# Projection stage of a two-layer hybrid model: scaling and convolution in pieces, transposes and Fourier groups in another order

## The edit

In layer 0 the scaling of block 1 goes from before the first tile to around tiles 0 and 1, half before and half after tile 1's head scaling, and that of block 2 goes behind tile 2's. In layer 1 the scaling of block 2 is halved in the same way, one half behind tile 1's head scaling and one behind tile 2's. Each convolution is cut into four parts, which VectorE runs between tiles 4 to 11, with a second buffer `cvb1`; its SiLU moves with it. The transposes of the cached keys come after the first two side groups. The Fourier groups u 0 and u 1 are run before the last transposes instead of in the attention's units 0 and 1; u 2 to 5 come one unit earlier, in units 1 to 4. The body of `fill` becomes the method `pe_fill` and is otherwise the same; it is left out of the diff, as are its calls.

```diff
@@ -69,7 +69,7 @@
 
 
 
-FILL_A = [(n, "u", n) for n in range(6)] + [
+FILL_A = [(-1, "u", 0), (-1, "u", 1)] + [(n - 1, "u", n) for n in range(2, 6)] + [
     (6, "ab", 0), (7, "ab", 1), (7, "tr", 0), (8, "ab", 2), (9, "ab", 3), (10, "ab", 4), (11, "ab", 5), (11, "tr", 1),
     (13, "ab", 6), (14, "d256", 0), (15, "ab", 7), (16, "d256", 1), (17, "ada", 4), (18, "ab", 8), (19, "ab", 9), (20, "ab", 10),
     (21, "ab", 11), (24, "d1k", 0), (27, "d1k", 1), (30, "d1k", 2), (33, "ny", 0), (37, "d1k", 3)]
@@ -116,8 +116,9 @@
 
 EXT_T = [2 * t + 2 for t in range(12)]
 
-CONV_T = {4: [0], 6: [1], 8: [2], 10: [3]}
-SILU_T = {5: [0], 7: [1], 9: [2], 11: [3]}
+CONV_T = {4: [(0, 0), (0, 1)], 5: [(0, 2), (0, 3), (1, 0)], 6: [(1, 1), (1, 2)], 7: [(1, 3), (2, 0)], 8: [(2, 1), (2, 2)],
+          9: [(2, 3), (3, 0)], 10: [(3, 1), (3, 2)], 11: [(3, 3)]}
+SILU_T = {6: [0], 8: [1], 10: [2], 11: [3]}
 
 
 FILLS = _fills()
@@ -257,7 +258,7 @@
 
             with contextlib.ExitStack() as sub:
                 self.pre = [sb(sub, "pre%d" % i, [128, T], F32) for i in range(2)]
-                self.cvb = sb(sub, "cvb", [128, T], F32)
+                self.cvb = [sb(sub, "cvb0", [128, T], F32)]
             with contextlib.ExitStack() as sub:
                 self.PT = [sb(sub, "PT%d" % i, [128, 2, 512], BF16) for i in range(4)]
                 self.atok = [sb(sub, "atok%d" % i, [128, 4, 512], BF16) for i in range(2)]
@@ -271,6 +272,8 @@
             with contextlib.ExitStack() as sub:
                 self.pre.append(sb(sub, "pre2", [128, T], F32))
             self.t1 = sb(ph, "t1", [64, TR], F32)
+            with contextlib.ExitStack() as sub:
+                self.cvb.append(sb(sub, "cvb1", [128, T], F32))
             self.Agt = sb(ph, "Agt", [64, TR], F32)
             self.ABt += [sb(ph, "ABt%d" % t, [128, 512], BF16) for t in range(2, 7)]
         self.xT = sb(st, "xT", [128, 8, T], F32)
@@ -893,23 +896,25 @@
         for t in range(TILES):
             if t + 1 < TILES:
                 project(t + 1)
+            for e in range(EXT_T[t - 1] if t else 0, EXT_T[t]):
+                extra(e)
             if t == 0:
 
                 pe.wait_ge(self.n_rt, 6 * l + 2)
                 k_transposes(0)
-            for e in range(EXT_T[t - 1] if t else 0, EXT_T[t]):
-                extra(e)
             if t >= 2 and t % 2 == 0:
                 q_transposes(t // 2 - 1)
                 k_transposes(t // 2)
+
+        pe.wait_ge(self.e_ev, 24 * (l + 1))
+        self.pe_fill(pe, l, "u", 0)
+        self.pe_fill(pe, l, "u", 1)
         q_transposes(5)
         k_transposes(6)
 
     def pe_attention(self, pe, l):
         banks = self.banks
         it0, un0 = len(AITEMS) * l, NU * l
-        wfu = self.w_view(("wvf", l), 512)
-
         def scores(u):
 
             i, j = UNITS[u]
...
@@ -1361,8 +1368,8 @@
         act.activation(out=self.hT[:, k, block * 512:(block + 1) * 512], in_=self.ntmp[k % 2][:], func=AF.Identity,
                        scale=self.mod(l, j, sname, k), bias=self.mod(l, j, shname, k)).then_inc(self.n_hT, 1)
 
-    def act_norm1(self, act, l, nt):
-        for k in range(8):
+    def act_norm1(self, act, l, nt, k0=0, k1=8):
+        for k in range(k0, k1):
             self.act_affine(act, 2 * l, nt, k)
 
     def act_qkv(self, act, l):
@@ -1417,7 +1424,6 @@
             self.act_norm1(act, l, 0)
             rsqrt(1)
             rsqrt(2)
-            self.act_norm1(act, l, 1)
         else:
 
             rsqrt(2)
@@ -1425,17 +1431,24 @@
         for c in range(2):
             act.copy(out=self.Vaug[:, 4 + c, :, 0:64], in_=self.vcs[:, c, :].rearrange("p (h d) -> p h d", d=64))
         first(0)
-        self.act_norm1(act, l, 2)
+        if l == 0:
+            self.act_norm1(act, l, 1, 0, 4)
         for t in range(TILES):
             if t + 1 < TILES:
                 first(t + 1)
-            for e in range(EXT_T[t - 1] if t else 0, EXT_T[t]):
+            for n, e in enumerate(range(EXT_T[t - 1] if t else 0, EXT_T[t])):
                 extra(e)
+                if t == 0 and l == 0:
+                    self.act_norm1(act, l, 1, 4 + 2 * n, 6 + 2 * n)
+                elif t == 1 and l == 0:
+                    self.act_norm1(act, l, 2, 4 * n, 4 * n + 4)
+                elif t < 2:
+                    self.act_norm1(act, l, 2, 4 * t + 2 * n, 4 * t + 2 * n + 2)
             if t >= 2 and t % 2 == 0:
                 self.act_qT(act, l, t // 2 - 1)
             for c in SILU_T.get(t, []):
                 act.wait_ge(self.c_cv, 4 * l + c + 1)
-                act.activation(out=self.qkmT[:, c, :], in_=self.cvb[:], func=AF.Silu).then_inc(self.c_si, 1)
+                act.activation(out=self.qkmT[:, c, :], in_=self.cvb[c % 2][:], func=AF.Silu).then_inc(self.c_si, 1)
         self.act_qT(act, l, 5)
 
     def act_qT(self, act, l, n):
@@ -1643,8 +1656,8 @@
         dve.tensor_tensor(out=self.ntmp[k % 2][:], in0=self.xT[:, k, block * 512:(block + 1) * 512], in1=self.nrs[nt][:],
                           op=ALU.mult).then_inc(self.n_tm, 1)
 
-    def dve_norm1(self, dve, l, nt):
-        for k in range(8):
+    def dve_norm1(self, dve, l, nt, k0=0, k1=8):
+        for k in range(k0, k1):
             self.dve_scale(dve, 2 * l, nt, k)
 
     def dve_qkv(self, dve, l):
@@ -1680,7 +1693,6 @@
 
         if l == 0:
             self.dve_norm1(dve, l, 0)
-            self.dve_norm1(dve, l, 1)
         else:
 
             dve.wait_ge(self.y_ps, 24 * l)
@@ -1701,42 +1713,62 @@
                                   in_=self.wg_raw[:, :, src0:src0 + 4].unsqueeze(2).to_broadcast([128, 8, 3, 4]))
         ins.then_inc(self.e_w, 1)
         first(0)
-        self.dve_norm1(dve, l, 2)
-        k_copy(0)
+        if l == 0:
+            self.dve_norm1(dve, l, 1, 0, 4)
         for t in range(TILES):
             if t + 1 < TILES:
                 first(t + 1)
+            if t == 0:
+                if l == 0:
+                    self.dve_norm1(dve, l, 1, 4, 8)
+                else:
+                    self.dve_norm1(dve, l, 2, 0, 4)
+                k_copy(0)
+            if t == 1:
+                self.dve_norm1(dve, l, 2, 0 if l == 0 else 4, 8)
             if t >= 2 and t % 2 == 0:
                 k_copy(t // 2)
-            for c in CONV_T.get(t, []):
-                self.dve_conv(dve, l, c)
+            for c, part in CONV_T.get(t, []):
+                self.dve_conv(dve, l, c, part)
         k_copy(6)
         for i in range(2):
             dve.wait_ge(self.d_ov[i], 32 * (l + 1))
             dve.wait_ge(self.d_ok[i], 32 * (l + 1))
 
-    def dve_conv(self, dve, l, c):
+    def dve_conv(self, dve, l, c, part):
+
         def done(ins):
             ins.then_inc(self.c_ch, 1)
             self.c_done += 1
 
-        pre, cvb = self.pre[c % 3], self.cvb
+        pre, cvb = self.pre[c % 3], self.cvb[c % 2]
         cw = [self.pv[:, PV_CONV[l] + c * 3 + j:PV_CONV[l] + c * 3 + j + 1] for j in range(3)]
-        dve.wait_ge(self.e_ev, 24 * l + EXTRA.index(("c", 3 * c + 2)) + 1)
-        if c >= 1:
-            dve.wait_ge(self.c_si, 4 * l + c)
-        done(dve.tensor_scalar(out=cvb[:], in0=pre[:], scalar1=cw[1], scalar2=None, op0=ALU.mult))
-        for n, (s0, Ts, _) in enumerate(SEQS):
+
+        def left(s0, Ts):
+            return dve.scalar_tensor_tensor(out=cvb[:, s0 + 1:s0 + Ts], in0=pre[:, s0:s0 + Ts - 1], scalar=cw[0],
+                                            in1=cvb[:, s0 + 1:s0 + Ts], op0=ALU.mult, op1=ALU.add)
+
+        def right(s0, Ts):
+            return dve.scalar_tensor_tensor(out=cvb[:, s0:s0 + Ts - 1], in0=pre[:, s0 + 1:s0 + Ts], scalar=cw[2],
+                                            in1=cvb[:, s0:s0 + Ts - 1], op0=ALU.mult, op1=ALU.add)
+
+        if part == 0:
+            dve.wait_ge(self.e_ev, 24 * l + EXTRA.index(("c", 3 * c + 2)) + 1)
+            if c >= 2:
+                dve.wait_ge(self.c_si, 4 * l + c - 1)
+            done(dve.tensor_scalar(out=cvb[:], in0=pre[:], scalar1=cw[1], scalar2=None, op0=ALU.mult))
+            return
+        dve.wait_ge(self.c_ch, self.c_done)
+        if part == 1:
+            left(*SEQS[0][:2])
+            done(left(*SEQS[1][:2]))
             dve.wait_ge(self.c_ch, self.c_done)
-            done(dve.scalar_tensor_tensor(out=cvb[:, s0 + 1:s0 + Ts], in0=pre[:, s0:s0 + Ts - 1], scalar=cw[0],
-                                          in1=cvb[:, s0 + 1:s0 + Ts], op0=ALU.mult, op1=ALU.add))
-            dve.wait_ge(self.c_ch, self.c_done)
-            ins = dve.scalar_tensor_tensor(out=cvb[:, s0:s0 + Ts - 1], in0=pre[:, s0 + 1:s0 + Ts], scalar=cw[2],
-                                           in1=cvb[:, s0:s0 + Ts - 1], op0=ALU.mult, op1=ALU.add)
-            if n < 2:
-                done(ins)
-            else:
-                ins.then_inc(self.c_cv, 1)
+            right(*SEQS[0][:2])
+            done(right(*SEQS[1][:2]))
+        if part == 2:
+            done(left(*SEQS[2][:2]))
+        if part == 3:
```

(71 more changed lines are left out.)

## The computation

```python
h = _rmsnorm(x, norm1_g) * (1 + scale1) + shift1
z = h @ w_in
qa, ka, va, qm, km, vm, om, gm, fu, bg = jnp.split(z, np.cumsum(IN_SIZES)[:-1].tolist(), axis=-1)
qa = _rmsnorm(qa.reshape(B, T, N_Q_HEADS, HEAD_DIM), q_norm_g)
ka = _rmsnorm(ka.reshape(B, T, N_KV_HEADS, HEAD_DIM), k_norm_g)
...
    qa = _rope_2d(qa, row, col)
    keys = jnp.concatenate([ctx[0].astype(ka.dtype), _rope_2d(ka, row, col)], axis=1)
...
attn = _attend(qa, keys, vals)
qk = jax.nn.silu(_short_conv(jnp.concatenate([qm, km], axis=-1), conv_w))
...
fo = _fourier(fu)
```

## Where the time went without the edit

| | before |
|---|---|
| median of 3 runs | 1894.65 us (1892.62 to 2078.11) |
| the profiled execution | 1891.24 us |
| its span (slowest core) | 1889.6 us |
| PE, DVE, ACT, POOL busy | 1688.5, 791.8, 689.9, 364.2 us |
| first projection matmul, layer 0 | 71.1 us |
| first score matmul, layer 0 | 202.6 us |
| last projection matmul begins, layer 1 | 1093.5 us |

### Its profile

The page is one execution under the profiler, slowest core; times in us unless marked ns, Lnnn a source line. Parts: engine busy times, 40 slices in busy tenths (PEclk is TensorE's granted clock), DMA queues, the critical chain, the costliest instruction groups (busy, mean ns, idle before and its releaser), DMA issues.

```text
span 1889.6 us, 29587 instructions; the slowest of 8 cores (1878.5 to 1889.6 us)
## 1 busy us (share of the span) xinstructions
PE 1688.5 (89%) x10808; PEld 840.5 (44%) x10808; DVE 791.8 (42%) x1183; ACT 689.9 (37%) x1038; POOL 364.2 (19%) x411
## 2 busy tenths in 40 slices
PE   5488778879999999999987878876999999999999
PEld 4243335644444444444434334563444444444454
DVE  1566564654445422121136756655444451221111
ACT  3535568332224511111144456943222361111111
POOL 2164111631101010000005710254111101010000
PEclk9689898889999999999998889988999999999999
DMA  9920549667556053434453034663763705334461
GB/s 216 181 93 20 77 65 133 82 119 133 56 51 73 1 67 45 55 36 47 53 75 138 10 61 68 98 79 66 139 74 35 89 1 67 45 45 46 60 96 56
DMA packets 226108, 139.61 MB, mean 74 GB/s; under 512 B 103472, under 2 KB 209840, under 8 KB 225968
## 3 DMA queue, kind: packets, MB, share of 16 engines
q0 software_dynamic: 190000, 95.33, 41.9%
q1 hardware_dynamic: 35968, 42.38, 7.2%
HBM read 211.52 MB, written 21.50 MB: 123 GB/s over the span
## 4 chain that ended last, share of the span: by engine, by line
PE 70%; DVE 9%; ACT 8%; issue 6%; DMA 3%; POOL 3%; DVEq 0%; ACTq 0%; another core or an unknown queue 0%; SPq 0%; POOLq 0%
PE bank L1271 24%; PE bank L1210 13%; PE bank L1287 12%; PE bank L1219 4%; PE bank L1240 4%; ACT PT_u L1453 3%; DMA adab_u<-w_ada 2%; PE bank L923 2%; PE bank L937 1%; DVE cvb_u L1731 1%; PE bank L958 1%; DVE ntmp_u L1643 1%; PE bank L845 1%; PE bank L986 1%; DMA vcs_u<-cv 1%
## 5 line engine op out<-in xcount | busy, mean ns | idle before, releaser
L1271 PE MATMUL bank<-hT_u,wb_u 128*128 128x512 bf16 x2112 | 456.2, 379 | 0.0
L1271 PEld LDWEIGHTS bank<-hT_u,wb_u 128*128 128x128 bf16 x2112 | 206.5, 98 | 249.2 <-issue 0.8
L1210 PE MATMUL bank<-hT_u,wb_u 128*128 128x512 bf16 x1152 | 260.4, 383 | 3.8 <-DVEq L1593 3.8
L2063 DVE TENSOR_TENSOR hid_u<-bank,fsl_u 128x512 bf16<-128x512 f32 x132 | 90.9, 692 | 348.4 <-ACT fsl_u L1571 348.4
L1287 PE MATMUL bank<-hid_u,wb_u 128*128 128x512 bf16 x1056 | 235.4, 379 | 0.0
L1571 ACT ACTIVATE fsl_u<-bank 128x512 bf16<-128x512 f32 x132 | 78.7, 597 | 354.7 <-PE bank L1271 353.9
L1453 ACT ACTIVATE PT_u<-bank 128x1024 bf16<-128x1024 f32 x176 | 168.1, 1034 | 60.8 <-PE bank L923 59.9
L1551 ACT ACTIVATE sg_u<-bank 128x512 f32<-128x512 f32 x144 | 86.0, 597 | 259.5 <-PE bank L1210 259.5
L1210 PEld LDWEIGHTS bank<-hT_u,wb_u 128*128 128x128 bf16 x1152 | 113.5, 99 | 142.7 <-issue 9.5
L1287 PEld LDWEIGHTS bank<-hid_u,wb_u 128*128 128x128 bf16 x1056 | 103.3, 98 | 119.7
L614 POOL DMA_DIRECT2D wb_u<-w_f x44 | 38.6, 891 | 435.2 <-PE bank L1271 357.4
(11 more groups left out here) (202 smaller groups left out, 2126.1 us busy)
## 6 DMA issues: line engine op xcount, KB each, us to landing
wb_u<-w_f POOLq DMA_DIRECT2D x44, 512.0 KB, 9.1
wb_u<-w_ada POOLq DMA_DIRECT2D x20, 1024.0 KB, 11.9
xs<-xT_u SPq DMA_DIRECT2D x6, 2048.0 KB, 22.0
wb_u<-w_in POOLq DMA_DIRECT2D x48, 256.0 KB, 6.0
xT_u<-xs SPq DMA_DIRECT2D x6, 2048.0 KB, 17.5
wb_u<-w_f POOLq DMA_DIRECT2D x16, 704.0 KB, 9.5
xtmp_u<-xin SPq DMA_DIRECT2D x12, 512.0 KB, 8.5
wb_u<-w_in POOLq DMA_DIRECT2D x6, 1024.0 KB, 37.3
```

The costliest lines, as they stand in the source:

```text
L1210: mm = pe.matmul(banks[(6 * i + gi) % 8][:], lhsT=gv[:, k, gi * 128:(gi + 1) * 128], rhs=self.hT[:, k, tok], start=(k == 0), stop=(k == 7))
L1271: mm = pe.matmul(banks[(2 * i + gv) % 8][:], lhsT=wv[:, k, c0:c0 + 128], rhs=self.hT[:, k, tok], start=(k == 0), stop=(k == 7))
L2063: dve.tensor_tensor(out=self.hid[:, j, nt * 512:(nt + 1) * 512], in0=self.banks[(2 * i + 1) % 8][:], in1=self.fsl[i % 2][:], op=ALU.mult). ...
```

## Timing with the edit

Change in run time: -1.1%.

The changed kernel takes 1873.51 us (median of 4 runs, 1871.25 to 2115.8) where the kernel before takes 1893.63 us (also of 4 runs, one more than in the table above); the ratio is 0.9892, with a 95% interval from 0.9869 to 0.9914. That is 1.1% less, about 20 us, inside the forecast range and some 10 us above the forecast of 1863 us. The slowest runs of both kernels are disturbed ones, which the ratio leaves out.

What follows compares the result with a forecast made beforehand. The prediction took a loop over VectorE and ScalarE in their fixed orders to pace the projection stage. Terms of 8, 4 and 4 us made 16 us per layer, 32 in two: 1894.65 - 32 = 1863 us, range 1845 to 1883 us.

Steps and rivals of the forecast that it cites:

- Convolution pieces no longer make a single block, so a round can fall towards what the busiest engine needs: Projection stage: a round of two tiles falls from about 21 to about 17 us; 8 us per layer counted.
- a loop over VectorE and ScalarE: Projection stage: both engines' fixed orders, not TensorE, set the pace; a round of two tiles and a convolution takes 21.7 us.
- Moving the scaling of later blocks off the first tiles: Projection stage: removes most of TensorE's 9.6 us wait for Vm per layer; 4 us per layer counted.
- The two early Fourier groups: End of the projection stage: they fill the wait there, worth about 4 us per layer.
- the next wall: Projection stage: GpSimd's rotations, busy 20.1 of 25 us, limit the rounds next, at about 17 us.

Runs made afterwards that it cites:

- run 21: Not a run label: in "all kernels with the late SiLU run 21 table loads", run is a verb and 21 counts the loads.

## Afterwards

### Why the prediction was right in its range and wrong in its reasons

The main cause of the gain is the SiLU's place on ScalarE, one tile later for the first three of each layer's four, and not the cutting of the convolution. The change as a whole takes the kernel from 1893.63 to 1873.51 us, a ratio of 0.9892. With the convolution whole again but the SiLU still a tile later, the ratio to the kernel before was 0.9871 (0.9792 to 0.995); with the convolution in pieces but the SiLU alone put back to its old tiles, it was 0.9985 (0.9962 to 1.0009), and with convolution and SiLU both as before 0.9996 (0.9985 to 1.0007). The projection stage, from its first matmul to the first score, took 130.4 us in each layer before and 123.2 and 120.6 us after; whole with a late SiLU 125.2 and 122.3, in pieces with an early SiLU 133.0 and 129.8. So the late SiLU, with the second buffer, is worth 7.8 and 10.1 us (from 133.0 and 132.4 with both old). The cuts on top of it are worth 2.0 us in layer 0; their 1.7 us in layer 1 are less than the cores differ by, and in the ratios (0.9871 and 0.9892) they do not show.

How it works is in the timelines of the two engines. Before, ScalarE idled for 7.35 us behind VectorE's convolution, then ran a table load of 1.28 us and a SiLU of 1.48 us, and only then the next tile's square, the first step of the heads' RMS scaling; VectorE meanwhile waited 1.50 us for that square and 2.15 us for the scaling's root behind a second table load. The two engines took turns, and load and SiLU lay on the chain that ended last (start us, us on it, what; the kernel before, then the changed one; `L1438` without a tile's name is the table load):

```profile
142.29 1.28 ACT L1438
143.59 1.48 ACT qkmT_u L1438
145.07 0.71 ACT sqqk_u L1380
```

```profile
185.12 1.03 ACT qkmT_u L1451
```

In layer 0 this chain before shows three such loads and four SiLUs, 9.8 us together; in the changed kernel it shows the last SiLU, above, and part of its load, 1.6 us together. A tile later the same load and SiLU run while VectorE is at the next convolution, and the wait of 1.50 us for the square is gone; the wait for the root behind the second load is not, it comes a tile later (2.15 us there too, with the convolution whole). The late place also lets two SiLUs follow each other at the end of a layer: all kernels with the late SiLU run 21 table loads, those with the early one 25. Four loads of 1.28 us are 5.1 us at most out of 17.9, so the larger part is the place and not the saved loads. With the second buffer the next convolution need not wait for the SiLU. That the late place needs it is read from the program's order: no run had the late SiLU on one buffer, and the run in pieces with an early SiLU had both buffers and no gain. The Trainium skill, "ScalarE: Activation LUTs", section "What ACT_TABLE_LOAD costs", gives about 1283 ns for a load, and 1380 ns more for a drain. The trace agrees with the first, 1.28 us each time, and shows none of the second: the load at 142.29 us stood right behind the copies before it, and the SiLU began at 143.59 us.

Step by step:

- "Convolution pieces no longer make a single block, so a round can fall towards what the busiest engine needs", counted as 8 us per layer. The size was near: the three rounds of two tiles in layer 0, from VectorE's head scaling of tile 5 to that of tile 11 (counted from 0), fell from 61.0 us in sum to 53.1. The reason was wrong: the prediction saw a loop over VectorE and ScalarE, but never named the SiLU, which the diff moved by one line, and without that line the pieces leave the rounds at 62.0 us in sum. The rows it read showed VectorE's convolutions on the chain; ScalarE's load and SiLU stood between them on the same chain and were passed over. So it is partly luck that the time fell inside the range: of the 16 us counted for the cuts they brought 2.0 us in layer 0 and no more that is clear of the spread, and a move that the forecast did not mention made up for it.
- "Moving the scaling of later blocks off the first tiles" was to bring 4 us per layer. This step failed. With the old scaling order and the cached keys' transposes alone put back the ratio was 0.9866, no worse than 0.9892. TensorE's wait for `Vm` (the mLSTM values, which ScalarE copies out of the banks), 19.2 us over both layers, turned into waits for `hT` (the scaled input), which grew from 9.7 to 26.2 us: the second tile's head scaling ended 9.7 us earlier in layer 0, but the fifth 1.4 us later (medians over the cores), because the next value groups had to wait, 9.7 and 2.6 us, for the very scaling that was put off.
- The two early Fourier groups were to bring 4 us per layer, 8 in all. With the six `u` groups alone put back the ratio was 0.9924, some 6 us more, by intervals that overlap a little; the attentions got 4.4 and 2.9 us longer and the stages less than 1 us shorter. Right, and probably a little too large.
- GpSimd's rotations as "the next wall" are not borne out. When TensorE's first transposes were moved so that the third rotation started at 107.36 instead of 114.67 us, the ratio was 0.9881, no different, and GpSimd idled later instead. In the changed kernel VectorE, busy for 17.72 us of the 20 from 130 to 150 us, waits there for ScalarE's roots, 0.87 us at a time, and not for GpSimd. No run took the rotations away.

By ratios, the convolution with its SiLU brings 0.0104 (19.7 us), the Fourier groups 0.0032 (6 us), the scaling order -0.0026 (-5 us, not certain): 20.7 us in sum, beside the 20.1 us measured for the whole. The forecast had 16, 8 and 8 us: 3.7 too little, 2 too much and 13 too much. These ratios contain a loss that lies behind the stages and attentions. At the end of layer 1's attention the changed kernel was 24.2 us ahead, at the merge's first matmul 20.8 us (differences of the medians over the cores). Between them TensorE was granted a lower clock on seven of the eight cores, shown here for core 4 before and after, in 80 us around the mLSTM steps, which begin 3 us into the first window and 8 us into the second (us, busy us of each engine, granted clock, DMA share, GB/s):

```profile
1232.00:1312.00 80.00, 56.73 (x812) 40.31 (x811) 50.64 (x104) 33.02 (x65) 43.08 (x63) 0.91 0.41 51
```

```profile
1208.00:1288.00 80.00, 61.74 (x810) 43.92 (x812) 44.45 (x99) 29.86 (x60) 42.83 (x63) 0.85 0.32 46
```

TensorE runs nearly as many matmuls in 61.74 us as in 56.73 us before, at a clock of 0.85 instead of 0.91. Over the whole stretch from the attention's end to the merge, with some 829 matmuls on every core, its busy time went from 59.4 to 62.4 us and the clock from 0.88 to 0.84 (medians over the cores, which lie between 0.82 and 0.92 before and between 0.82 and 0.86 after). No run here set the clock, so that this is the cause of those 3.4 us is read from the trace and not shown by an experiment.

### What to carry to other kernels

Where two engines hand a small chain back and forth, look at what else stands in the fixed order of either one, at the moment when the other waits: an operation that nobody needs yet belongs behind the next tile, where the other engine is busy for long; here a second buffer went with it. Cutting a long block brought nothing here while such an operation still waited for the block's end. Work that is put off from the start of a stage comes back as a wait at its first reader, so follow each wait to that reader before it is counted as saved.

### What the runs showed of the hardware

A small product of VectorE is much slower while GpSimd rotates. The same product of the head scaling in the changed kernel, at tile 5 (counted from 0) during the rotations and at tile 8 after they had ended (161.6 us):

```profile
129.89 1.10 DVE L1692 TENSOR_TENSOR qkn_u<-qkn_u,pv_u 128x256 f32<-128x256 f32 x1
...
162.08 0.41 DVE L1692 TENSOR_TENSOR qkn_u<-qkn_u,pv_u 128x256 f32<-128x256 f32 x1
```

It took 1.10 us beside them and 0.41 us alone. Of the 192 such products on the eight cores of this trace, the 112 with no GpSimd arithmetic beside them took 0.41 to 0.42 us, the 56 with it beside them throughout 1.08 to 1.10 us. The Trainium skill, "GPSIMD Engine Reference", section "Specifications", says that GpSimd's ways into SBUF are shared with VectorE, with contention for VectorE instructions with two SBUF inputs; this product is one, and the trace agrees. What the stage would take without the rotations was not tried.
